# Where the reciprocal root of RMSNorm is computed for row blocks 16 to 20

## The edit

ACT makes rstd (Ln, then Exp) for every block that it squares in layer 0's loop, so now also for blocks 16 to 20. POOL makes its own rstd only from block 21 on, and in iterations 11 to 15 it scales between the two casts, as it does before iteration 11. The other lines only count semaphores anew.

```diff
                     for b in blocks(t)[:1]:
                         square(b)
-                        if b < NP:
-                            rstd(b)
+                        rstd(b)
                     conv_tap(t, 1)
...
             def rstd(b):
                 col = SS[:, b % 4:b % 4 + 1]
-                n = 2 * (b - NP)
+                n = 2 * (b - NP - 5)
...
             def scale(b):
-                if b < NP:
+                if b < NP + 5:
                     e.wait_ge(act_rs, 2 * b + 2)
                 else:
-                    e.wait_ge(pool_rs, 2 * (b - NP) + 2)
+                    e.wait_ge(pool_rs, 2 * (b - NP - 5) + 2)
...
                     cast(t, 0)
-                    if t + 5 < NP:
-                        scale(t + 5)
+                    scale(t + 5)
                     cast(t, 1)
-                    if t + 5 >= NP:
-                        rstd(t + 5)
-                        scale(t + 5)
```

## The program it belongs to

```python
def rmsnorm(x, g):
    xf = x.astype(jnp.float32)
    y = xf * lax.rsqrt(jnp.mean(xf * xf, axis=-1, keepdims=True) + EPS)
    return (y * g.astype(jnp.float32)).astype(x.dtype)

def recurrent_layer(x, conv_buf, h0, pos, g, w_in, conv_w, conv_b, ...):   # layer 0
    u = rmsnorm(x, g)
    xb, gate = jnp.split(u @ w_in, 2, axis=-1)
    xc, new_buf = causal_conv(xb, conv_buf, conv_w, conv_b)
    hs, hT = rg_lru(xc, h0, pos, w_r, b_r, w_i, b_i, lam)
    y = (hs.astype(x.dtype) * jax.nn.silu(gate)) @ w_out
    return x + y, new_buf, hT.astype(x.dtype)

def pool_layer(x, pool_buf, pos, g, w_in, w_grp, b_grp, scale, w_out):     # layer 1
    u = rmsnorm(x, g)
    ...                       # moving means of 2, 4, 8, 16 rows, a grouped projection
    y = (z * jax.nn.silu(gate)) @ w_out
    return x + y, ext[:, -P:]
...
# after both layers: y = rmsnorm(h, final_norm)
```

## Baseline

| | |
|---|---|
| time, median of 3 runs | 512.22 us (511.63 to 546.01) |
| profiled execution, its own time | 513.47 us |
| span of the profile, slowest core | 511.9 us |
| busy, share of the span: PE, DVE, ACT, POOL | 83%, 77%, 60%, 50% |
| chain that ended last, shares: PE, DVE, POOL, ACT | 42%, 21%, 7%, 5% |
| each of the two rstd steps on ACT (L521, L523), 16 times, the last from 172.9 us | median 203 ns |
| the two rstd steps on POOL (L1090, L1092), 16 times, from 192.6 us | median 667 and 580 ns |
| scaling on POOL (L1099), 28 times | median 1119, longest 2785 ns |
| eight transposes on PE (L276), in the iteration from 170.78 us and in that from 184.92 us | 0.61 us, 1.01 us |
| sixteen matmuls of the input projection after them | 3.62 us, 4.82 us |

### One profiled run, no edit

The page is one execution under the profiler, slowest core; times in us unless marked ns, Lnnn a source line. Parts: engine busy times, 40 slices in busy tenths (PEclk is TensorE's granted clock), DMA queues, the critical chain, the costliest instruction groups (busy, mean ns, idle before and its releaser), DMA issues.

```text
span 511.9 us, 8332 instructions; the slowest of 8 cores (506.5 to 511.9 us)
## 1 busy us (share of the span) xinstructions
PE 424.9 (83%) x2312; PEld 198.8 (39%) x2312; DVE 395.1 (77%) x501; ACT 306.0 (60%) x442; POOL 257.0 (50%) x315
## 2 busy tenths in 40 slices
PE   2667477898887896878888999979979999999991
PEld 1233133343333343333444455434435455444440
DVE  2737959999999999999979756876875775787565
ACT  5369689989988987886865332324644542443322
POOL 0456758867677758666667502333430641232131
PEclk9978788899999998989989989999989999999996
DMA  7999999978952233321325432722213322322185
GB/s 237 247 180 218 187 208 169 176 153 124 223 185 97 88 126 124 124 92 73 120 87 146 143 124 78 230 100 83 83 43 123 105 83 83 104 83 83 42 277 202
DMA packets 30868, 69.77 MB, mean 136 GB/s; under 512 B 2435, under 2 KB 15747, under 8 KB 30806
## 3 DMA queue, kind: packets, MB, share of 16 engines
q1 hardware_dynamic: 19350, 57.17, 33.6%
q0 software_dynamic: 11472, 12.06, 17.1%
HBM read 63.64 MB, written 18.36 MB: 160 GB/s over the span
## 4 chain that ended last, share of the span: by engine, by line
PE 42%; DVE 21%; issue 13%; DMA 11%; POOL 7%; ACT 5%; DVEq 1%; SPq 1%; POOLq 0%; ACTq 0%
PE PG L303 13%; PE PO L470 10%; PE PA L303 8%; DMA W_in<-a_w_in 7%; DVE WK L733 6%; DMA HG<-a_w_in 3%; PE PR L328 3%; DVE WK L759 3%; DVE ST L766 2%; PE PO L276 2%; DVE WK L797 2%; POOL HG L1083 2%; PE PG L380 2%; DVE WK L723 2%; ACT L552 2%
## 5 line engine op out<-in xcount | busy, mean ns | idle before, releaser
L303 PE MATMUL PG<-UT,W_in 128*128 128x512 bf16 x512 | 127.3, 400 | 13.4 <-DMA W_in<-a_w_in 7.0
L303 PE MATMUL PA<-UT,W_in 128*128 128x512 bf16 x512 | 121.7, 393 | 1.6 <-DVE UT L717 1.6
L470 PE MATMUL PO<-W_out,HG 128*128 128x512 bf16 x464 | 104.9, 379 | 4.3 <-POOL HG L1083 3.9
L543 ACT ACTIVATE WK<-PG 128x1024 f32<-128x1024 f32 x32 | 32.8, 1024 | 96.1 <-PE PG L303 90.6
L303 PEld LDWEIGHTS PG<-UT,W_in 128*128 128x128 bf16 x512 | 51.8, 102 | 82.4 <-issue 29.5
L733 DVE SCALAR_TENSOR_TENSOR WK<-PA,VT,WK 128x511 f32<-128x511 f32 (+2 forms) x96 | 71.7, 747 | 12.6 <-ACT WK L534 5.5
L303 PEld LDWEIGHTS PA<-UT,W_in 128*128 128x128 bf16 x512 | 50.5, 101 | 60.1 <-issue 9.5
L1115 POOL COPY ST<-EXT 128x15 f32<-128x15 f32 x32 | 11.4, 360 | 111.9 <-ACT EXT L574 111.9
L470 PEld LDWEIGHTS PO<-W_out,HG 128*128 128x128 bf16 x464 | 44.4, 98 | 58.4 <-issue 7.9
L717 DVE TENSOR_TENSOR UT<-PO,VT 128x1024 bf16<-128x1024 bf16 x30 | 36.5, 1216 | 37.1 <-PE PO L276 36.9
L759 DVE TENSOR_TENSOR_SCAN WK<-WK,ST 128x512 f32<-128x512 f32 x32 | 43.4, 1398 | 3.6 <-DVE WK L749 3.6
(11 more groups left out here) (174 smaller groups left out, 655.6 us busy)
## 6 DMA issues: line engine op xcount, KB each, us to landing
XR<-x_p SPq DMA_DIRECT2D x34, 512.0 KB, 4.8
XN<-x_p SPq DMA_DIRECT2D x30, 512.0 KB, 4.2
x_p<-XR SPq DMA_DIRECT2D x16, 512.0 KB, 3.0
y_p<-XR SPq DMA_DIRECT2D x16, 512.0 KB, 2.9
W_in<-b_w_in POOLq DMA_DIRECT2D x4, 1024.0 KB, 17.9
W_in<-a_w_in POOLq DMA_DIRECT2D x2, 1024.0 KB, 29.3
W_out<-a_w_out POOLq DMA_DIRECT2D x2, 1024.0 KB, 36.3
W_out<-b_w_out POOLq DMA_DIRECT2D x2, 1024.0 KB, 15.0
```

Source lines behind the costliest of these rows:

```text
L303: last = e.matmul((PG if half else PA)[:, ci, :], lhsT=W_in[l][:, k, m * 128:(m + 1) * 128], rhs=ut[:, k, :], start=(k == 0), stop=(k == N ...
L470: last = e.matmul(bank[:, half, :], lhsT=hg[:, k, s * 128:(s + 1) * 128], rhs=W_out[l][:, k, half * 512:(half + 1) * 512], start=(k == 0), ...
L543: e.activation(out=SG[t % 2], in_=PG[:, :, :], func=AF.Silu).then_inc(act_sil, 1)
```

## Measured

Faster: a run takes 1.2% less time than it did.

The kernel takes 508.43 us (median of 12 runs) against 515.2 us of the kernel before (12 runs). The ratio is 0.988, with a 95% interval of 0.9854 to 0.9906, so the change saves about 6.2 us (4.8 to 7.5). The ratio leaves out runs in which part of the chip was disturbed.

What follows compares the result with a forecast made beforehand. The prediction took DVE to bound layer 0: iterations 11 to 15 at about 14.14 instead of 15.25 us save 5.6 us, and layer 1 starts earlier by the whole amount. That gave 506.6 us, between 504.0 and 509.5.

Steps and rivals of the forecast that it cites:

- DVE sets the pace: Layer 0: DVE hardly idles in iteration 10; iterations 11 to 15 should go from 15.25 to about 14.14 us each.
- The sum: Iterations 11 to 15 in layer 0: 76.26 - 5 x 14.14 = 5.6 us saved.
- Scan and copy: DVE, iterations 11 to 15: 0.81 us of each iteration's gain from the scan, the rest from the copy's waits for transposes.
- slack: PE, layer 0: earlier transposes give some slack, counted as nothing, since DVE's scan and POOL's product release the next output projection.
- Which half of the change does it: Iterations 11 to 15: the surplus, 15.25 against 14.14 us each, comes from where POOL's scaling lies.
- No cost on ScalarE: Iterations 11 to 15: two added ACT steps of 0.2 us each, placed where iteration 10 bears them without a DVE wait.
- Nothing given back in layer 1: From iteration 16 on: POOL's work moves along, so layer 1 starts earlier by the whole amount, with no fixed date.
- The counter-case: Change of layers: PE idles longer, then sixteen matmuls take 4.82, not 3.62 us; five groups take back 6.0 us, giving 512.6.

## Afterwards

### Why the prediction was right

**The main cause.** GpSimd's scaling of a row block ran beside DVE's scan, and the two did not run at once. It made the scan 3.27 us long instead of 2.46, on the engine that sets the pace of layer 0, in five iterations: 4.05 us of the 5.6 us saved. The clearest sign is a kernel with the change to which one such GpSimd pass per iteration was added beside the scan. No instruction in these iterations waited for its result, and the scan was back at 3.19 to 3.21 us and iterations 13 to 15 at 14.89 us instead of 14.14. The five together went from 70.7 to 76.3 us, 3.7 us of it by the scan and the rest because GpSimd fell behind in the first two. Beside the convolution the same pass cost 1.2 us.

**That DVE sets the pace, and five iterations fall to the length of the one before them.** Right: 14.14 us each was forecast and measured, on all eight cores.

**The sum.** 5.6 us was forecast and 5.6 us came, in exactly the iterations named. End to end it was 6.2 us (4.8 to 7.5). The time, 508.43 us, is 1.8 us above the 506.6 us forecast: the forecast subtracted from a median of three runs (512.22 us), the kernel before has 515.2 us over twelve, 3.0 us more, and the medians over all twelve runs fell by 6.8 us and not by 5.6.

**Scan and copy.** The forecast gave the scan 0.81 us an iteration and the rest, 0.3 us, to DVE's copy of the transposed block, which waited for late transposes. The scan's part was right. The rest was right in sum only (5.6 - 4.05 = 1.5 us), and that was luck: the copy's wait by itself cost next to nothing. On the profiled core the 1.5 us lay in two iterations, 15.89 and 15.49 us long, while the other three were 14.95 to 14.97 us, the scan's 0.81 and hardly more. In two of those three the copy waited 0.47 to 0.48 us too, but the copy of the state behind it was as much shorter, about 1.02 instead of 1.44 us, because it waits for GpSimd's gated product anyhow. In the 15.89 us iteration, the first of the five, that product itself was late:

```profile
198.53 2.34 POOL L1083 TENSOR_TENSOR HG<-WK 128x1024 bf16<-128x1024 f32 x1
...
198.94 1.96 DVE L766 TENSOR_TENSOR ST<-WK 128x2 f32<-128x2 f32 x1
```

Behind the late scaling GpSimd still had five small steps for the convolution's history, which only this iteration of the five has. So the gated product began 1.22 us after the scan's end, in the next iteration 0.27 us after it, and the copy of the state ended with it: about 0.95 us. (On three cores the two engines met one instruction later, and the loss lies in the second iteration, 13.7 and 17.2 us instead of 15.9 and 15.0.) In the 15.49 us iteration the last 0.44 us came by way of PE, for whose slack the forecast counted nothing. Its rows in the timeline and the windows of the kernel before, around the idle time in front of the transposes; the clock is the column PEclk:

```profile
227.46 1.01 PE L276 MATMUL PO<-IDENTB,XS 128*128 128x128 bf16 x8 [1.80 <-POOL XS L1099]
...
228.26 4.76 PE L303 MATMUL PA<-UT,W_in 128*128 128x512 bf16 x16
...
232.38 2.46 DVE L733 SCALAR_TENSOR_TENSOR WK<-PA,VT,WK 128x511 f32<-128x511 f32 x3 [0.44 <-ACT WK L534]
```

```profile
core 5: us, PE busy (x) PEld busy (x) DVE busy (x) ACT busy (x) POOL busy (x), PEclk, DMA share, GB/s
...
225.70:227.40 1.70, 0.00 (x0) 0.00 (x0) 1.70 (x2) 1.68 (x4) 1.40 (x1) 0.92 0.01 2
227.50:230.00 2.50, 2.50 (x13) 1.40 (x14) 2.02 (x3) 2.34 (x3) 1.56 (x1) 0.50 0.74 203
230.50:233.00 2.50, 2.50 (x13) 1.12 (x12) 2.06 (x3) 1.50 (x2) 2.50 (x2) 0.99 0.36 146
```

After 1.80 us without work PE ran at 0.50, the lower level of 1.2 GHz, and was back at 2.4 GHz by 230.5 us. The sixteen matmuls of the projection took 4.76 us instead of 3.62, ScalarE's first step of the convolution waited for them, and DVE's convolution for that. After the change the transposes follow at once, and the clock in that stage of iteration 11 is 1.00, where it was 0.50.

**Which half of the change does it.** The forecast put all of the surplus on where the scaling lies and counted nothing for the engine that makes rstd. With the old place and rstd on ScalarE the five iterations took 74.4 us, with the early place and rstd on GpSimd 73.0, against 76.3 before and 70.7 after. So the place is worth 3.3 to 3.7 us and the engine 1.9 to 2.3 us by itself; part of that, up to 0.7 us, is an output projection at PE's lower clock, which some cores of the two mixed kernels had. Where only rstd was moved, the scaling came beside the product in front of the scan and stretched that instead, 1.82 for 1.22 us. Where only the place was moved, the two steps pushed the scaling into a three-column addition, 0.57 for 0.16 us, which covers the 0.31 us that each iteration was still over 14.14. So in both the same waiting for each other is seen.

**No cost on ScalarE.** Right: the two steps of 0.20 us stand where the convolution does not wait for ScalarE, and the iterations are 14.14 us with them.

**Nothing given back in layer 1.** Right: from the start of iteration 16 to the end it is 250.2 us before and 250.5 us after (medians over the cores). The counter-case, that PE would idle longer and then work at the lower clock for several stages, did not come true. In layer 0 it was the reverse: on the profiled cores three of the five input projections behind the transposes took 4.76 to 4.89 us before, and all five take 3.62 us after. Around the first output projection behind the change of layers PE idles 2.33 us instead of 1.62, and its sixteen matmuls take 3.61 us both times.

### What to carry to other kernels

On an engine that sets the pace, compare the length of one instruction across iterations: the same scan at 2.46 and 3.27 us is a collision, and the rows of the other engines at that moment name the partner. Before moving a GpSimd pass, look at what DVE does at that time: beside an instruction that reads PSUM and one SBUF tile it was free here, beside one that reads two SBUF tiles it cost 0.6 to 0.8 us, and moving only half of the chain carried the collision to the next such instruction. A wait that goes away (the copy's 0.48 us) brings nothing where a later wait ends at the same time.

### What the runs showed of the hardware

Very small instructions wait for a long one to end, too. The two-step rstd on one column took 0.19 and 0.55 us beside the convolution, but 1.54 us for its second step beside a product of two SBUF tiles, and a DVE addition of three columns went from 0.16 to 0.57 us.

The recorded length of a GpSimd pass includes such waiting: the added pass shows 2.14 us beside the scan and 1.12 us beside the convolution, with the same operands. A group's mean hides it; the minimum beside the longest shows it (the scaling before the change: 1.12 us in the median and nearly at its minimum, 2.79 us at its longest).
